# Gated delta rule: the 32 triangular inverses ahead of the recurrence, 16x16 blocks on VectorE, then three doublings over all pairs

### What is the reference?

```python
g = -jnp.exp(a_log) * jax.nn.softplus(a + dt_bias); beta = jax.nn.sigmoid(b)
# per direction, head and chunk, g = cumsum(g) within the chunk
kb = k * beta[..., None]
lower = jnp.einsum('bhncd,bhnsd->bhncs', kb, k) * dec_strict
rhs = jnp.concatenate([v * beta[..., None], kb * jnp.exp(g)[..., None]], axis=-1)
sol = lax.linalg.triangular_solve(lower, rhs, left_side=True, lower=True, unit_diagonal=True)
u, w = sol[..., :dv], sol[..., dv:]
intra = jnp.einsum('bhncd,bhnsd->bhncs', q, k) * dec_incl
def step(state, xs):
    v_new = u_c - w_c @ state
    o_c = q_c @ state + intra_c @ v_new
    state = state * jnp.exp(gl_c) + k_c.T @ v_new
```

### What does the change do?

`stage_gdn_prep` is gone. Its norms and decays are made in the block of `stage_na` that lays out the bias. `stage_gdn` now has five phases: for all tiles, the products and the decays (LW, IN, and the transpose IT of IN); for each direction, the inverses of the 16x16 diagonal blocks of its 16 matrices, by substitution in 15 steps on VectorE; for all eight pairs of step and direction, the doublings at block sizes 16, 32 and 64, with the transpose T made anew by TensorE between them; W for all pairs; then the recurrence, with only the products that need the state.

```diff
@@ stage_na, the block of the bias: TensorE @@
+                    for c in range(8):
+                        pe.wait_ge(squared, c + 1)
+                        mm = pe.matmul(self.psum[0:8, 7, :], self.cst(C_E8 + 7 - c, 8), SQ[:, c, :], ...)
                     pe.wait_ge(laid, 2 * NA_H * 16)
...
+                    pe.wait_ge(g_made, 1)
+                    for d in range(2):
+                        for kind, tri in enumerate(((C_LE, C_GE)[d], (C_GT, C_LT)[d], C_ONES)):
+                            mm = pe.matmul(to[:, :, 4 * d:4 * d + 4], self.cst(tri), B.g[:, :, 4 * d:4 * d + 4], ...)
@@ the same, VectorE @@
+                    bias_half(0)
+                    bias_half(1)
+                    dve.wait_ge(summed, 1)
...
+                    self.log1p(dve, link, u, s2, acc, acc)
...
+                    dve.sem_inc(g_made, 1)
+                    for j in range(2, 2 * NA_H):
+                        bias_half(j)
...
@@ stage_gdn, GpSimd @@
+                    def expand(d):
+                        pool.wait_ge(solved, d + 1)
+                        for n in range(TT):
+                            pool.tensor_tensor(
+                                T[:, 2 * n + d, :, :].rearrange("p h (b j) -> p h b j", j=16),
+                                X[:, d, GH * n:GH * (n + 1), :].unsqueeze(2).to_broadcast([P, GH, 8, 16]),
+                                self.cst(C_BLK, 8).unsqueeze(1).unsqueeze(3).to_broadcast([P, GH, 8, 16]),
+                                ALU.mult).then_inc(expanded, 1)
...
+                    mask(0)
+                    mask(1)
+                    pool.tensor_copy(PICK.rearrange("p k (b r) -> p k b r", r=16), ...).then_inc(picks_made, 1)
+                    for t in range(TT):
+                        mask_decay(t)
+                        mask(t + 2)
+                    expand(0)
+                    expand(1)
+                    for q in range(4):
+                        step_inputs(q)
+                    for q in range(NQ):
+                        keys_beta(q)
...
@@ ScalarE @@
+                    def cut(d):
+                        act.wait_ge(lw_made, NQ)
+                        for r in range(4):
+                            rr = slice(32 * r, 32 * r + 32)
+                            ins = act.activation(
+                                L32[rr, d, :, :].rearrange("p (n h) j -> p n h j", h=GH),
+                                LW[rr, d::2, :, rr], ACT.Copy)
...
+                    def keep_rows(d):
+                        for x in range(16):
+                            k = (15 - x, x)[d]
+                            act.wait_ge(replicated, 16 * d + x + 1)
+                            act.activation(LB[d][:, k, :, :], bank(x % 2)[:, 0:256]..., ACT.Copy).then_inc(lb_kept, 1)
@@ TensorE @@
+                    for s in TOP:
+                        for q, (n, d) in enumerate(PAIRS):
...
+                            if i >= 2:
+                                pe.wait_ge(y_kept, i - 1)
+                            for h in range(GH):
+                                mm = pe.matmul(split(bank(q % 2)[:, h * 64:(h + 1) * 64], s), LW[:, q, h, :],
+                                               half(U[:, q, h, :], s, 1 - d), start=True, stop=True)
+                            mm.then_inc(y_summed, 1)
+                        for q, (n, d) in enumerate(PAIRS):
+                            i = at_level(s, q)
+                            pe.wait_ge(y_kept, i + 1)
...
+                            for h in range(GH):
+                                mm = pe.matmul(bank(2 + q % 2)[:, h * 64:(h + 1) * 64], T[:, q, h, :],
+                                               Y[d][:, n, h, :], start=True, stop=True)
+                            mm.then_inc(z_summed, 1)
+                        if s < TOP[-1]:
+                            for q in range(NQ):
+                                pe.wait_ge(u_done, at_level(s, q) + 1)
+                                turn(U[:, q, :, :])
...
+                            for h in range(GH):
+                                mm = pe.matmul(hcol(bank(d), h), U[:, q, h, :], VB[:, q % 4, h, :],
+                                               start=True, stop=(n == 0))
+                                if n:
+                                    mm = pe.matmul(hcol(bank(d), h), T[:, q, h, :], S[:, d, h, :], ...)
+                            mm.then_inc(v_summed, 1)
...
@@ VectorE @@
+                    def products(t):
...
+                            for h in range(GH):
+                                ins = dve.scalar_tensor_tensor(
+                                    LW[:, slot_of(t, d), h, :], hcol(bank(3), h), B.beta[:, t, 4 * d + h:4 * d + h + 1],
+                                    E[:, t % 2, d, h, :], ALU.mult, ALU.mult)
...
+                    def solve(d):
+                        for x in range(1, 16):
+                            j = (15 - x, x)[d]
+                            ks = (slice(j, 16), slice(0, j + 1))[d]
+                            n = x + 1
+                            dve.wait_ge(lb_kept, 16 * d + x + 1)
+                            link(dve.tensor_tensor(prod[:, d, :, 0:n], X[:, d, :, ks],
+                                                   LB[d][:, ks, :, j].rearrange("p k m -> p m k"), ALU.mult))
+                            ins = dve.tensor_reduce(X[:, d, :, j], prod[:, d, :, 0:n], AX.X, ALU.add)
...
+                    for s in TOP:
+                        for q, (n, d) in enumerate(PAIRS):
...
+                            dve.tensor_tensor(Y[d][:, n, :, :], bank(q % 2)[:, 0:256]..., level..., ALU.mult) \
+                               .then_inc(y_kept, 1)
+                        for q, (n, d) in enumerate(PAIRS):
...
+                            dve.tensor_tensor(u, u, z, ALU.subtract).then_inc(u_done, 1)
```

More of the change, by code:

```diff
@@ L45 @@
 C_TOK = C_IOTA + 128
-C_N = C_TOK + TT
+C_BLK = C_TOK + TT
+C_D16, C_N16, C_HALF, C_E8 = C_BLK + 8, C_BLK + 24, C_BLK + 40, C_BLK + 42
+C_N = C_E8 + 15
 def shape_constants():
@@ L739, in _ @@
                 def _(sp):
-                    src = self.i["na_rpb"]
+                    for dst, src, n in ((alog, i["gdn_a_log"], 8), (dtb, i["gdn_dt_bias"], 8),
+                                        (B.gnw, i["gdn_norm_w"], P)):
+                        sp.dma_start(dst[:, :], bass.AP(src.tensor, 0, [[0, P], [1, n]])).then_inc(loaded, 16)
+                    src = i["na_rpb"]
                     for part in range(2):
@@ new lines, in _ @@
+                def _(act):
+                    for c in range(8):
+                        act.activation(SQ[:, c, :], B.G[:, c, :], ACT.Square).then_inc(squared, 1)
+                    act.activation(B.beta[:, :, :], B.GAB[:, :, 8:16], ACT.Sigmoid).then_inc(sigm, 1)
+                    act.wait_ge(row_summed, 1)
+                    act.activation(rowsum[:, :], self.psum[0:8, 7, :], ACT.Copy).then_inc(row_kept, 1)
+                    act.wait_ge(rooted, 1)
+                    act.activation(B.rqk[:, :, :], B.rqk[:, :, :], ACT.Sqrt).then_inc(rooted, 1)
+                    act.wait_ge(absed, 1)
+                    act.activation(tmp[:, 1, :], tmp[:, 1, :], ACT.Exp, scale=-1.0).then_inc(exped, 1)
+                    act.wait_ge(loaded, 48)
+                    act.activation(alog[:, :], alog[:, :], ACT.Exp).then_inc(exped, 1)
+                    act.wait_ge(summed_g, 1)
+                    act.activation(B.ex[:, :, :, :].rearrange("p a t h -> p (a t h)"), self.psum[:, 6, 0:96], ACT.Exp) \
+                       .then_inc(exped_g, 1)
@@ L756, in _, with bias_half @@
                 @block.vector
                 def _(dve):
+                    link = self.dve_link.on(dve)
                     win = self.cst(C_WIN, 64).unsqueeze(1).to_broadcast([P, 7, 64])
-                    for j in range(2 * NA_H):
+                    def bias_half(j):
                         dve.wait_ge(flipped, j + 1)
                         dve.tensor_tensor(bias[:, j // 2, (j % 2) * 7:(j % 2 + 1) * 7, :],
-                                          self.psum[:, j, 0:half].rearrange("p (r c) -> p r c", r=7), win,
+                                          self.psum[:, j % 6, 0:half].rearrange("p (r c) -> p r c", r=7), win,
@@ L763, in _ @@
                                           ALU.add).then_inc(made, 1)
+                    x, u, s2, acc = (tmp[:, n, :] for n in range(4))
+                    xt = x.rearrange("p (t c) -> p t c", t=TT)
+                    dve.wait_ge(loaded, 48)
+                    link(dve.tensor_tensor(xt, B.GAB[:, :, 0:8], dtb[:, :].unsqueeze(1).to_broadcast([P, TT, 8]), ALU.add))
+                    link(dve.tensor_scalar(u, x, -1.0, None, ALU.mult))
+                    link(dve.tensor_tensor(u, u, x, ALU.max))
@@ new lines, in _ @@
+                    dve.sem_inc(absed, 1)
+                    bias_half(0)
+                    bias_half(1)
+                    dve.wait_ge(summed, 1)
```

(264 more changed lines are left out.)

488 lines of the change are left out of this document (173 added, 315 removed).

### What does the profiler show before the change?

How to read it: one execution, slowest core, us unless ns; L and a number is a source line. 1 busy time by engine, 2 the same in 40 slices (tenths; PEclk the granted TensorE clock), 3 DMA queues, 4 the chain that set the end, 5 groups by cost and what they waited for, 6 DMA issues and landing times. The chain is left out here.

```text
span 2441.0 us, 24605 instructions
## 1 busy us (share of the span) xinstructions
PE 2019.5 (83%) x9349; PEld 1298.6 (53%) x9349; DVE 927.7 (38%) x2105; ACT 466.0 (19%) x868; POOL 139.4 (6%) x175
## 2 busy tenths in 40 slices
PE   3999785999967377778787855999999996999896
PEld 2454435888944244444444424444444445888684
DVE  6789432555552211111010115012222265666435
ACT  3011130000011011111111104012444213232221
POOL 0111001211000100000000010000000000000000
PEclk9999776688887588989899975999999998999898
DMA  9786300600021299999999964101021124333210
GB/s 340 249 292 202 72 2 6 128 1 1 1 78 30 92 390 390 390 393 389 393 385 397 391 254 155 69 35 70 35 69 69 48 69 108 87 86 104 86 52 35
DMA packets 151084, 393.14 MB, mean 161 GB/s; under 512 B 20675, under 2 KB 74397, under 8 KB 142173
## 3 DMA queue, kind: packets, MB, share of 16 engines
q1 hardware_dynamic: 130477, 327.83, 37.9%
q0 software_dynamic: 15088, 55.32, 6.8%
q10 hardware_dynamic: 5440, 8.92, 1.0%
HBM read 370.79 MB, written 21.26 MB: 161 GB/s over the span
## 5 line engine op out<-in xcount | busy, mean ns | idle before, releaser
L1704 PE MATMUL psum<-ring,ex_XT 128*64 128x256 f32 x2176 | 302.3, 440 | 119.1 <-DMA ring<-in_expert_w 117.4
L1704 PEld LDWEIGHTS psum<-ring,ex_XT 128*64 128x64 f32 x2176 | 190.8, 159 | 222.5 <-issue 142.3
L2085 PE MATMUL psum<-HT,ring 128*128 128x512 f32 x512 | 234.7, 615 | 0.0
L1786 DVE TENSOR_TENSOR ex_hidden<-ex_silu,psum 128x256 f32<-128x256 f32 x34 | 14.3, 421 | 407.0 <-PE psum L1704 394.0
L501 PE MATMUL psum<-HT,ring 128*128 128x512 f32 x352 | 164.8, 610 | 3.9 <-PEq L378 3.9
L2085 PEld LDWEIGHTS psum<-HT,ring 128*128 128x128 f32 x512 | 99.0, 196 | 126.9 <-issue 126.5
L192 PE MATMUL psum<-HT_hi,up_w_hi 128*128 128x512 f32 x352 | 138.0, 392 | 8.1 <-DVE up_w_lo L184 8.1
L194 PE MATMUL psum<-HT_hi,up_w_lo 128*128 128x512 f32 x352 | 139.6, 397 | 0.0
L193 PE MATMUL psum<-HT_lo,up_w_hi 128*128 128x512 f32 x352 | 139.1, 395 | 0.0
L1715 PE MATMUL psum<-ring,ex_hiddenT 128*64 128x512 f32 x544 | 126.7, 608 | 12.9 <-DMA ring<-in_expert_w 12.7
L339 DVE SCALAR_TENSOR_TENSOR mod_acc<-mod_weights,cols,mod_acc 128x256 f32<-128x256 f32 x224 | 108.6, 485 | 8.0
(11 more groups left out here) (390 smaller groups left out, 2965.0 us busy)
## 6 DMA issues: line engine op xcount, KB each, us to landing
ring<-in_expert_w SPq DMA_DIRECT2D x102, 2048.0 KB, 12.7
ring<-in_w_in SPq DMA_DIRECT2D x17, 2048.0 KB, 11.0
mod_weights<-in_w_ada POOLq DMA_DIRECT2D x26, 1024.0 KB, 5.8
ring<-in_w_up SPq DMA_DIRECT2D x44, 512.0 KB, 6.1
OG<-in_w_ada POOLq DMA_DIRECT2D x14, 1024.0 KB, 5.8
ring<-in_w_down SPq DMA_DIRECT2D x5, 2048.0 KB, 7.7
expert_rows<-ex_out ACTq DMA_DIRECT2D x68, 128.0 KB, 7.3
ring<-in_w_out SPq DMA_DIRECT2D x4, 2048.0 KB, 7.9
```

Source lines behind the costliest of these rows:

```text
L1704: mm = pe.matmul(bank[g * BLK:(g + 1) * BLK, :], XT[:, k, :], up_w[m][:, k, g * HW:(g + 1) * HW], start=(k == 0), stop=(k == KD - 1))
L2085: mm = pe.matmul(bank, slot[:, k, cols(c % 4)], self.HT[:, k, :], start=(k == 0), stop=(k == KD - 1))
```

### What were the times without the change?

| | us |
|---|---|
| time, median of 3 runs | 2437.63 (2430.43 to 2440.95) |
| the profiled execution's own time | 2443.01 |
| its span | 2441.0 |
| TensorE (PE) busy | 2019.5 (83%) |
| VectorE (DVE) busy | 927.7 (38%) |
| ScalarE (ACT) busy | 466.0 (19%) |
| GpSimd (POOL) busy | 139.4 (6%) |

### What happened to the run time?

New time over old: 0.9467, so faster.

| | before | after |
|---|---|---|
| time, median of 4 runs, us | 2437.72 (2430.43 to 2440.95) | 2305.92 (2303.9 to 2311.68) |
| ratio to before, 95% interval | | 0.9467 (0.944 to 0.9494) |
| span of the profiled execution, us | 2441.0 | 2309.8 |
| TensorE busy, us | 2019.5 | 1924.1 |
| VectorE busy, us | 927.7 | 861.5 |

The kernel became 131.8 us faster. The forecast was 2302 us, between 2262 and 2345.

What follows compares the result with a forecast made beforehand. The prediction took TensorE's small matmuls as the bound: a 331 us region, less 185 us for the new stage and 10 us of returning preparation, saves 136 us, so 2437.6 becomes 2302 us, 8 times in 10 between 2262 and 2345.

Steps and rivals of the forecast that it cites:

- TensorE bounds the region through the count of its small matmuls: Four old steps: 250.2 us, with TensorE busy 228.3 us on 1540 small matmuls of 148 ns each.
- mean clock of 0.80: Granted TensorE clock in the four old steps, used in the prediction's account of their 250.2 us.
- Preparation, 53 us saved net: Of 63.1 us of preparation about 10 come back; most norms and decays fill TensorE's 15.5 us load wait before bias matmuls.
- The new stage, 185 us: Sum of the estimates for the phases of the new stage, against 268 us before.
- Products 40: New stage: 16 GpSimd masks at 1150 ns and 64 scalar_tensor_tensor at 343 ns alternate over two buffers, 40 us.
- Substitution 35: New stage: 32 rows copied by ScalarE, 60 short VectorE operations at most 415 ns each, plus cutting and expanding, 35 us.
- Doublings 60: New stage: three levels of 16 groups of four matmuls, plus 16 groups of transposes, about 0.9 us a group, 60 us.
- W 10: New stage: W in 8 groups, 10 us.
- Recurrence 40: New stage: about 40 matmuls a step plus the chain through ScalarE, key product and two states; 10 us a step, 40 us.
- a price of about 35 us spread over work in bursts: Main doubt: at half clock, seen before where TensorE worked in bursts, the new stage's PE parts cost about 35 us more.
- by turns of two banks: Doublings in the new stage: with two banks in turn, a group takes about 0.9 us.
- The strongest way to a slower time: Strided VectorE and GpSimd operands and many hand-overs double every new group or more; stage 350 us, total 2465; slower 0.03.

### Why was the prediction right in its total, and where its steps missed?

**The main cause of the 131.8 us.** TensorE had far fewer of the small matmuls of the inverses to do (the profile has 1216 records of them before and 480 after, beside 64 that feed the substitution), and it did most of them without the short waits behind which its clock stood at half; a shorter preparation is the third part. With the inverses batched and the preparation rewritten, but all seven doublings kept, the kernel took 2338.5 us, 98.4 us less than the kernel before beside it. Putting the substitution on VectorE in place of the four smallest doublings brought the other 32.6 us. The traces split the first of these parts: the doublings, W and recurrence fell from 250.2 to 173.6 us (76.6 less), and what went ahead of them from 81.2 us of preparation and lead-in to 33.8 us of products plus 8.0 us in the bias block (39.4 less). That is 116.0 us; the attention and the stages behind, a little longer in that trace, take some 8.5 us of it, so that the two profiled executions differ by 107.5 us (the medians by 98.4). Of the 76.6 us, 31.5 come from the clock: the kernel before, changed in nothing but 18 useless matmuls in six waits of 2.1 to 3.8 us, took 2403.9 us, 33.4 us less, and its four steps 218.7 us. How the other 45 us divide into fewer matmuls, fewer waits and more clock was not run apart.

**TensorE bounds the region through the count of its small matmuls: right, and not the whole.** Without the four smallest doublings the kernel before took 118.2 us less, 7.4 us for each of 16, so the count does set the time, though at the clock of that form. But the prediction took the mean clock of 0.80 as given for the old form. It was an outcome of that form: around and behind waits of 2.1 to 2.3 us stretches of 10 us had a clock of 0.50 to 0.69, and filling six such waits raised the mean to 0.94.

**Preparation, 53 us saved net, because most of it falls into the wait for the load: right in size, wrong in its reason.** The 63.1 us went and the bias block grew by 8.0 us. But the place is worth little: with the same instructions in a block of their own the kernel took 2312.5 us, 6.6 us more, with intervals that overlap. That block lasted 20.5 us, of which the wait does hide 12.5; the attention, 57.9 us with them in the wait and 52.7 without, takes 5.2 of that back, for a cause that stays open. The 63.1 us of before became short because 32 matmuls of one column (18.2 us with their squares) and 24 of four columns became 8 wide ones and 6 (the profile counts each of these float32 matmuls twice), and because the transposes and products of keys moved into the first phase of the new stage.

**The new stage, 185 us: measured 185.2 us, by luck: of five estimates four missed, two each way.** Products 40, measured 34.3. Substitution 35, measured 40.8. Doublings 60, measured 67.5. W 10, measured 10.0. Recurrence 40, measured 32.6. The sum hit since the errors cancelled (-5.7, +5.8, +7.5, 0, -7.4). The attention, which got 3.2 us longer, was not in the prediction's sum.

**The step that failed: the doublings at 60 us, with the clock left outside the sum as a price of about 35 us spread over work in bursts.** They took 67.5 us. The pace itself was right at full clock: a group of four products took 0.89 us for the estimated 0.9, though not by turns of two banks, since TensorE never waited for one (14.3 us of 14.3 busy in the last doubling); a group of transposes took 0.64 us, with waits of 0.3 us. That would make 19.4 us for a doubling with its T and 53.1 us for all three. What was not seen is one wait: VectorE's second substitution and GpSimd's expansion behind it leave TensorE idle for 7.4 us, and the first doubling then ran at a clock of 0.52 and took 33.8 us instead of 19.4. With that wait filled by 12 useless matmuls the kernel took 2289.8 us, so this one wait cost 16.1 us through the clock; in the traces 14.4 us of it lie in that doubling. Products, later doublings, W and recurrence ran at 0.95 to 1.00. Only the substitution phase was low besides, at 0.77, and from 412.8 us on its longer chain was VectorE's.

The Trainium skill, "TensorE: Matmul & The Clock Gate", section "HAM oscillation — how this bites in real kernels", states that waits of TensorE between bursts of matmuls send the clock back to the half rate again and again, and that a loop restructured so that TensorE stays fed cures it. The traces agree: 0.80 with the doublings step by step, 1.00 with the same seven doublings over all pairs.

**The strongest way to a slower time, strided operands and hand-overs at twice the estimate:** it did not come about (a stage of 350 us makes 2467 us by the prediction's own sum, not the 2465 that it gave). The substitution, the phase with the most strided operands, took 40.8 us and not 70, of which 5.1 us are eight copies of 32x512 pieces on ScalarE.

### What carries over to other kernels?

Read the granted clock stretch by stretch beside the waits of TensorE: the price of a wait is its own length and the slow matmuls behind it, and the second part can be the larger one (useless matmuls in six waits of 14.6 us in all left them as long and saved 33.4 us). The independent small inverses were better batched ahead of the recurrence that uses them, even with all seven doublings kept (76.6 us in the traces), and where another engine has to finish first, give TensorE work across that wait, if need be useless work (16.1 us here for 12 matmuls). And when a preparation is moved into a gap, time it by itself as well: here its rewriting, not its new place, made it cheap.

### What did the runs show of the hardware?

The clock fell to 0.50 at waits of only 2.1 us in the kernel before. In the kernel after it came back late: behind the 7.4 us wait, which ended at 437.3, TensorE was busy almost without a gap and the clock was still 0.50 in the last stretch here.

```profile
430.00:437.00 7.00, 0.00 (x0) 0.00 (x0) 5.65 (x13) 0.51 (x2) 0.86 (x1) 0.68 0.00 1
437.00:445.00 8.00, 7.75 (x35) 6.86 (x35) 0.68 (x2) 2.39 (x4) 8.00 (x9) 0.50 0.01 2
445.00:455.00 10.00, 10.00 (x49) 10.00 (x48) 2.31 (x7) 0.00 (x0) 5.20 (x6) 0.50 0.00 0
455.00:465.00 10.00, 10.00 (x49) 10.00 (x48) 2.52 (x6) 0.00 (x0) 0.00 (x0) 0.50 0.00 0
465.00:469.00 4.00, 4.00 (x20) 4.00 (x20) 1.20 (x3) 0.00 (x0) 0.00 (x0) 0.50 0.02 4
```

Some instructions of VectorE slow down while GpSimd works. In the substitution of the kernel after, a product of 128x48 took 0.25 us by itself and 0.85 us while GpSimd expanded the other direction's blocks (422.5 to 426.7 us); the 128x16 reductions between them did not change:

```profile
410.43 0.25 DVE L1304 TENSOR_TENSOR gdn_diag<-gdn_inverse,G 128x48 f32<-128x48 f32 x1 [0.42 <-ACT G L1031]
410.70 0.20 DVE L1306 TENSOR_REDUCE gdn_inverse<-gdn_diag 128x16 f32<-128x48 f32 x1
```

```profile
422.78 0.85 DVE L1304 TENSOR_TENSOR gdn_diag<-gdn_inverse,gdn_spare 128x48 f32<-128x48 f32 x1
423.66 0.20 DVE L1306 TENSOR_REDUCE gdn_inverse<-gdn_diag 128x16 f32<-128x48 f32 x1
```

The Trainium skill, "GPSIMD Engine Reference", section "Specifications", states that GpSimd shares its interfaces to SBUF with VectorE and contends with VectorE's instructions of two SBUF inputs. The trace agrees: the instruction with two inputs slowed down, the one with a single input did not. The cost here is about 2 us, and no run took it away.
